# Own places in the stream of products for logits, transposes and value pairs, and a shared search whose end is cut in two

## The diff under test

Four things change. In `prompt`, which lists the attention of blocks 2 to 7, a piece of logits, a piece of transposes and a pair of values were one group and are now groups of their own, and the two query low halves of the first block too. The longer lists go over the same number of places. The last part of a shared search is divided into two events, `low` and `exact`, and the events of B2's search (`late`) are spread over the first 66 groups of attention instead of one to each of the first groups. The zeroing of the query low halves goes from VectorE (in `queries`) to GpSimd, which writes the whole tiles ahead of time and signals with a semaphore. In detail:

```diff
@@ -201,13 +201,13 @@
             tr = [("ptr", *one, i) for i in range(len(page_groups(one[0])))] if one else []
             pv = [("pv", *units[i]) for i in (s - 3, s - 2)] if s > 2 and s % 2 else []
             if s == 0:
-                groups += [[("qb", now[0], 0), ("qb", now[0], 1)], [("ql", now[0], 0), ("ql", now[0], 1)], []]
+                groups += [[("qb", now[0], 0), ("qb", now[0], 1)], [("ql", now[0], 0)], [("ql", now[0], 1)]]
             elif now and now[1] == 4 and now[0] + 1 in blocks:
                 groups += [[("qb", now[0] + 1, 0)], [("ql", now[0] + 1, 0)]]
             elif now and now[1] == 0:
                 groups += [[("qb", now[0], 1)], [("ql", now[0], 1)]]
             for i in range(max(len(qk), len(tr), 1)):
-                groups.append(qk[i:i + 1] + (pv if i == 0 else []) + tr[i:i + 1])
+                groups += ([pv] if pv and i == 0 else []) + [qk[i:i + 1], tr[i:i + 1]]
         return groups
 
     def samples(self):
@@ -305,14 +305,15 @@
 
         first = self.two_chunks(1, range(FT - 2))
         units = self.prompt(BLOCKS[1])[1:]
-        chosen = lambda name: [[("exact", name)], [("room", name)]] + [[(step, b)] for b in SEARCH[name] for step in ("ties", "pick")]
-        side = [[("bt", "B1", j)] for j in range(EARLY, 32)] + chosen("B1")[:4]
+        chosen = lambda name: [[("low", name)], [("exact", name)], [("room", name)]] + [[(step, b)] for b in SEARCH[name] for step in ("ties", "pick")]
+        side = [[("bt", "B1", j)] for j in range(EARLY, 32)] + chosen("B1")[:5]
         side[-2] += [("qb", 4, 0), ("qb", 4, 1)]
         late = [[("bt", "B2", j)] for j in range(32)] + chosen("B2")
         late[4:4] = [[("ties", 5)]]
         late[8:8] = [[("pick", 5)]]
-        for i, g in enumerate(units):
-            side.append((late[i] if i < len(late) else []) + g)
+        for i, g in enumerate(late):
+            units[i * 66 // len(late)].extend(g)
+        side += units
         ev += weave(first, side + [[]] + mixed(1), 1, -6)
 
         ev += self.out_proj(1)
@@ -618,6 +619,7 @@
         v_t, v_copied, masks_ready = sem("v_t"), sem("v_copied"), sem("masks_ready")
         top_step, smask_ready = sem("top_step"), sem("smask_ready")
         s_cand_ready, s_signs_added, b_cand_ready, b_signs_added = sem("s_cand_ready"), sem("s_signs_added"), sem("b_cand_ready"), sem("b_signs_added")
+        q_zero = sem("q_zero")
         q_hi_done, q_ready, qs_step, qs_ready = sem("q_hi_done"), sem("q_ready"), sem("qs_step"), sem("qs_ready")
         qk_done, smax_done, max_step, nb_done, exp_done, ri_done = sem("qk_done"), sem("smax_done"), sem("max_step"), sem("nb_done"), sem("exp_done"), sem("ri_done")
         tr_done, pt_done, pv_done, inv_done, o_done = sem("tr_done"), sem("pt_done"), sem("pv_done"), sem("inv_done"), sem("o_done")
@@ -830,6 +832,16 @@
                 last.then_inc(qs_ready, 1)
                 pool.wait_ge(qs_ready, 1)
 
+            def blank_queries(b, half):
+                if b in (0, 4) and half == 0:
+                    g = group(b)
+                    if b == 0:
+                        pool.wait_ge(smask_ready, 1)
+                    pool.wait_ge(prod_done, last_in[g] + 1)
+                    for s in range(2):
+                        last = g_.memset(qb_lo[g][s][:, :, :, :].bitcast(f32), 0.0)
+                    last.then_inc(q_zero, 1)
+
             def mix(g, j):
                 pool.wait_ge(mix_hi, 8 * g + 2 * j + 2)
                 g_.tensor_tensor(xn_lo[g][:, 4 + j, :], convf[g][:, j, :], xn_hi[g][:, 4 + j, :].bitcast(f32), ALU.subtract).then_inc(mixc_ready, 1)
@@ -841,7 +853,7 @@
                 last.then_inc(pe_ready, 1)
 
             does = {"begin": begin, "sp": split, "scale": scale, "sil": pad, "qs": sample_queries,
-                    "mix": mix, "pe": embed}
+                    "qb": blank_queries, "mix": mix, "pe": embed}
             for e in events:
                 if e[0] in does:
                     does[e[0]](*e[1:])
@@ -1355,10 +1367,12 @@
                 v.tensor_scalar(level, both, level, None, ALU.bitwise_xor)
                 dve.drain()
 
+            def lowest_level(name):
+                shared_choice(name, 31)
+                lowest_dropped(b_cands, b_drops, b_extra)
+
             def exact_level(name):
                 b = SEARCH[name][1]
-                shared_choice(name, 31)
-                lowest_dropped(b_cands, b_drops, b_extra)
                 v.tensor_scalar(hits_of(name, 31)[b][:, :], sc(b), b_extra[:, 2:3], None, ALU.is_ge, ALU.add, accum_out=b_extra[:, 1:2])
                 dve.drain()
                 v.tensor_scalar(drop[:, 1:2], b_extra[:, 1:2], TOPK - 0.5, -1.0, ALU.is_ge, ALU.mult)
@@ -1496,10 +1510,7 @@
             def queries(b, half):
                 g = group(b)
                 dve.wait_ge(q_hi_done, n("qb", b, half))
-                if b in (0, 4) and half == 0:
-                    for s in range(2):
-                        for h in range(2):
-                            v.memset(qb_lo[g][s][64 - 64 * h:128 - 64 * h, h, :, :].bitcast(f32), 0.0)
+                dve.wait_ge(q_zero, g + 1)
                 for h in range(2):
                     rows = slice(64 * h, 64 * h + 64)
                     last = v.tensor_tensor(qb_lo[g][half][rows, h, :, :], attn[g][rows, 2 * half:2 * half + 2, lcol(b):lcol(b) + 128],
@@ -1575,7 +1586,7 @@
 
             does = {"begin": begin, "ql": queries, "sq": square, "sums": sums, "scale": scale, "p": product, "d": add,
                     "iw": head_weights, "prep": prepare, "wm": head_matrix, "isc": index_scores, "bt": threshold_bit,
-                    "exact": exact_level, "room": places_left, "ties": number_ties, "pick": choose, "st": sample_bit, "sties": sample_choice, "qk": logits, "ptr": inverse,
+                    "low": lowest_level, "exact": exact_level, "room": places_left, "ties": number_ties, "pick": choose, "st": sample_bit, "sties": sample_choice, "qk": logits, "ptr": inverse,
                     "pv": attended, "kq": sample_logits, "vp": sample_part, "vf": sample_share, "vo": sample_out, "mix": mix}
             for e in events:
                 if e[0] in does:
```

## The program it belongs to

```python
def indexer_select(iq, iw, ik, qpos, topk):              # topk = 256
    logits = jnp.einsum('bthd,bld->bthl', iq, ik) * (IDX_DIM ** -0.5)
    score = jnp.einsum('bth,bthl->btl', iw * (N_IDX_HEADS ** -0.5), jax.nn.relu(logits))
    adm = jnp.arange(ik.shape[1])[None, :] <= qpos[:, None]
    _, idx = lax.top_k(jnp.where(adm[None], score, -jnp.inf), topk)
    return idx, idx <= qpos[None, :, None]

def gqa_attend(q, k_sel, v_sel, valid):                  # 8 query heads, 2 key heads, dim 64
    s = jnp.where(valid, jnp.einsum('btngd,btknd->btngk', qg, k_sel) * (HEAD_DIM ** -0.5), -jnp.inf)
    return jnp.einsum('btngk,btknd->btngd', jax.nn.softmax(s, axis=-1), v_sel)

def decoder_layer(x, pe, mixer, ...):
    x = x + 0.5 * swiglu(rms_norm(x, g_ffn1), w1_gate, w1_up, w1_down)      # 1024 -> 2816 -> 1024
    mixed, state = mixer(rms_norm(x, g_mix) @ w_in)     # 512 columns attention, 512 a short gated convolution
    x = x + mixed @ w_out
    x = x + 0.5 * swiglu(rms_norm(x, g_ffn2), w2_gate, w2_up, w2_down)
    gate = jax.nn.sigmoid(rms_norm(x, g_ple) @ w_ple_gate)
    return x + gate * (pe @ w_ple_proj), state
```

## Baseline

| | |
|---|---|
| time, median of 3 runs | 2473.66 us (2472.79 to 2482.37) |
| profiled execution, its own time | 2474.76 us |
| its span in the profile | 2473.0 us |
| TensorE busy (matmuls) | 2353.7 us, 95% |
| VectorE busy | 1196.4 us, 48% |
| ScalarE busy | 1077.6 us, 44% |
| GpSimd busy | 913.4 us, 37% |
| mean granted TensorE clock | 0.989 of full speed |

### Profiler output for the unedited kernel

The page is one execution under the profiler, slowest core; times in us unless marked ns, Lnnn a source line. Parts: engine busy times, 40 slices in busy tenths (PEclk is TensorE's granted clock), DMA queues, the critical chain, the costliest instruction groups (busy, mean ns, idle before and its releaser), DMA issues.

```text
span 2473.0 us, 39625 instructions
## 1 busy us (share of the span) xinstructions
PE 2353.7 (95%) x14790; PEld 2064.6 (83%) x14790; DVE 1196.4 (48%) x3033; ACT 1077.6 (44%) x1794; POOL 913.4 (37%) x449
## 2 busy tenths in 40 slices
PE   6999999998999999999999988889999999999998
PEld 6999999866976677778977987889998988888887
DVE  3232322543777666654466676664442323322444
ACT  4222222653554454464463547755542333322432
POOL 5334343323444222233543332222234445544440
PEclk9999999999999999999999999999999999999999
DMA  5243345564655766423322221111123232332222
GB/s 190 92 124 102 102 128 164 183 216 141 203 173 181 216 183 182 142 77 114 112 88 77 78 69 52 56 56 65 56 69 113 76 111 95 103 103 93 94 77 82
DMA packets 162242, 286.84 MB, mean 116 GB/s; under 512 B 16129, under 2 KB 102402, under 8 KB 157954
## 3 DMA queue, kind: packets, MB, share of 16 engines
q1 hardware_dynamic: 159360, 280.58, 35.3%
q10 hardware_dynamic: 2690, 3.72, 0.4%
HBM read 273.90 MB, written 52.29 MB: 132 GB/s over the span
## 4 chain that ended last, share of the span: by engine, by line
PE 76%; DVE 10%; ACT 5%; issue 3%; DMA 2%; DVEq 2%; POOL 1%; ACTq 0%; SPq 0%
PE ps L1591 23%; PE ps L1593 22%; PE ps L1592 22%; PE ps L1811 1%; PE ps L1793 1%; PE ps L1833 1%; PE ps L1861 1%; DMA raw<-in_w_gu 1%; ACT w_hi L881 1%; DMA idxp<-idx_flat 1%; DVE hits L1298 1%; POOL d_lo L807 1%; PE ps L1726 1%; PE ps L1739 1%; ACT L926 1%
## 5 line engine op out<-in xcount | busy, mean ns | idle before, releaser
L807 POOL TENSOR_TENSOR w_lo<-raw,w_hi 128x1024 fp32r<-128x1024 f32 x250 | 601.9, 2408 | 1013.1 <-ACT w_hi L881 1012.5
L1591 PE MATMUL ps<-xna_hi,w_hi 128*128 128x288 f32 x2000 | 600.2, 300 | 15.7 <-DVE xna_lo L1118 5.1
L1592 PE MATMUL ps<-xna_lo,w_hi 128*128 128x288 f32 x2000 | 592.6, 296 | 0.0
L1593 PE MATMUL ps<-xna_hi,w_lo 128*128 128x288 f32 x2000 | 592.6, 296 | 0.0
L1591 PEld LDWEIGHTS ps<-xna_hi,w_hi 128*128 128x128 f32 x2000 | 379.2, 190 | 28.8 <-issue 12.8
L1591 PE MATMUL ps<-xnb_hi,w_hi 128*128 128x512 f32 x1000 | 399.4, 399 | 0.0
L1593 PE MATMUL ps<-xnb_hi,w_lo 128*128 128x512 f32 x1000 | 390.7, 391 | 0.0
L1592 PE MATMUL ps<-xnb_lo,w_hi 128*128 128x512 f32 x1000 | 390.0, 390 | 0.0
L1592 PEld LDWEIGHTS ps<-xna_lo,w_hi 128*128 128x128 f32 x2000 | 379.1, 190 | 0.3
L1593 PEld LDWEIGHTS ps<-xna_hi,w_lo 128*128 128x128 f32 x2000 | 378.7, 189 | 0.0
L807 POOL TENSOR_TENSOR d_lo<-raw,d_hi 128x1024 fp32r<-128x1024 f32 x90 | 218.6, 2429 | 424.1 <-ACT d_hi L881 424.0
(11 more groups left out here) (312 smaller groups left out, 3423.5 us busy)
## 6 DMA issues: line engine op xcount, KB each, us to landing
raw<-in_w_gu SPq DMA_DIRECT2D x176, 512.0 KB, 3.5
raw<-in_w_d SPq DMA_DIRECT2D x88, 512.0 KB, 3.5
raw<-in_w_ring SPq DMA_DIRECT2D x74, 512.0 KB, 3.5
kv_flat<-in_vk_pages SPq DMA_DIRECT2D x256, 128.0 KB, 3.2
pages<-kv_flat SPq DMA_DIRECT2D x64, 512.0 KB, 5.3
idx_flat<-in_idx_pages SPq DMA_DIRECT2D x256, 32.0 KB, 2.4
idxp<-idx_flat SPq DMA_DIRECT2D x8, 1024.0 KB, 7.0
x_spill<-xa SPq DMA_DIRECT2D x4, 576.0 KB, 4.4
```

The source lines that it names most:

```text
L807: g_.tensor_tensor(lo[slot][:, :, :], raw[l % 2][:, :, :], hi[slot][:, :, :].bitcast(f32), ALU.subtract).then_inc(lo_done, 1)
L1591: mm(out, shi, mhi, start=first, stop=False)
L1592: mm(out, shi, mlo, start=False, stop=False)
L1593: return mm(out, slo, mhi, start=False, stop=last)
```

## Timing with the edit

The edit cost 2.3% of the run time.

| | before | after |
|---|---|---|
| time, median | 2473.3 us (2472.79 to 2482.37) | 2533.13 us (2527.64 to 2536.67) |
| ratio, 95% interval | | 1.0232 (1.0216 to 1.0248) |
| span of the profiled execution | 2473.0 us | 2534.9 us |
| TensorE busy, matmuls | 2353.7 us, 14790 | 2371.0 us, 14790 |
| mean granted TensorE clock | 0.989 | 0.981 |

The account below looks back on a forecast made before the run. TensorE was taken to bound the kernel, losing time to other engines mainly in the second feed-forward; search +17, attention waits -12, samples +3, blocks 2 and 3 -4 gave +4 us, 2478 us, range 2452 to 2498.

Parts of the forecast that it names:

- the compressed search costs time: Second feed-forward: 29 steps finishing the first shared search get 22 places instead of 36, some 17 us of new TensorE waiting.
- the sum: Whole kernel: +17 (search) - 12 (attention waits) + 3 (samples) - 4 (blocks 2 and 3) = +4 us.
- the sample stretch loses 3 us: First feed-forward: sample stretch packed closer, 137 groups instead of 111 on 112 places, about 3 us lost.
- blocks 2 and 3 give 4 back: First feed-forward, behind the samples: blocks 2 and 3 are spread wider and return about 4 us.
- logits, transposes and values further apart give back 12 us: Second feed-forward: wider spacing gives back about 12 of 30.7 us in three TensorE waits, mostly the attention ones.
- blanking on GpSimd and the divided search end are small: Query low halves: work is hardly removed, blanking them on GpSimd is about 1 us; no separate figure for the search end.
- The way to the other side: Dense stretch: if waits are collisions, not VectorE load, search costs almost nothing, 25 us go, 2450 us; faster had chance 0.30.

## Afterwards

### Why the prediction was wrong

The prediction was 2478 us with a range of 2452 to 2498, and the kernel took 2533.13 us, 2.3% more than before. The main cause of the measured outcome is that the longer list of groups took places in the stream of products away from the samples and from the first shared search, and these did not run faster by as much as the products taken from them: the samples were 4.8 us quicker for 27 us of products less, the search 17 us for 26. With logits, values and transposes in one group as before and empty groups in the place of the others, the kernel took 2520.08 us, 1.0187 of the kernel before (1.0167 to 1.0206). The second cause is the new place of the values, right behind their transposes.

**That the compressed search costs time: right in sign and mechanism, but its 17 us were too much for the search itself, and what follows the search lost where the sum had a gain.** The first shared search got 22 places instead of 36. With the new places alone, its last bit came 159.7 us after the mark between the two halves, the first transpose of the head weights of group `b` (1439.5 - 1279.8), instead of 176.7 us (1436.1 - 1259.4): 17 us sooner. But TensorE was busy for 144.86 us up to there instead of 171.15, 26 us of products less, so it stood idle for 14.8 us instead of 5.6. That is 9 us for the search. Of the 14.8, 8.2 us are one wait for the low halves of the first down weights, which lasted 2.0 us before. In the changed kernel it is the same 8.2 us: ScalarE began the high half of the second tile at 1434.64 us, between counts of the search, GpSimd had the low half at 1438.11, and the product started at 1438.16. A step of the search took 2.1 us there and not the 2.4 us that the prediction estimated; by its own figures 29 steps, 0.7 us too long each, would have cost 20 us, not 17. All that follows the first half became 23.8 us longer, so some 14 us lie behind the search's last bit. While the second search ran, the granted clock was 0.90 with the new places alone (1439.5 to 1612.2 us) instead of 0.97 (1436.1 to 1617.7); the spread of the second search and the attention behind it were not measured apart.

**That the sample stretch loses 3 us and blocks 2 and 3 give 4 back: mis-sized.** With the new places alone the first half lost 20.4 us. It is the same mechanism as in the search, and the prediction had worked it out for the one list and not for the other. The samples got 65 places instead of 79; they took 256.6 us instead of 261.4 in the changed kernel, and TensorE stood idle for 20.2 us of that stretch instead of 4.7. With the old places given back and the division kept, it was 4 us again. TensorE's busy share there before, 255.27 of 260 us, says only that the samples were just covered by products, not that they would shrink with them. What bounds the samples' own time was not isolated.

**That logits, transposes and values further apart give back 12 us: wrong in sign.** With the division whole, but the samples and searches on the places that they had before, the kernel took 2510.86 us, 1.0134 (1.0113 to 1.0154), so the division alone costs. The prediction counted places between pieces of one kind and overlooked that the order had changed too: the values did not move away from their transposes but towards them. Before, the values stood behind the next logits, at least a whole group after the transposes whose copies they read, 1.0 place in the first feed-forward and 1.3 in the second; after, they stand in the very next group, about 0.8 of a place on, ahead of those logits. TensorE comes to them while ScalarE, in the order of the same list, still has query halves, an exponential and a weight split ahead of the copy: one such wait lasted 3.60 us, in 1.84 us of which ScalarE itself waited for VectorE. With the values put back behind the logits, and two groups behind their transposes, the logits and transposes still apart, it took 2480.88 us, 1.0027 (1.0015 to 1.0038). So the loss of the division is the values' place; logits and transposes apart cost next to nothing and gave nothing. With the values alone ahead of the logits, but two groups behind the transposes, it took 2493.07 us, 1.0080 (1.0064 to 1.0097): more distance means less waiting, and the logits between spare the rest.

**That blanking on GpSimd and the divided search end are small: right.** Alone they gave 2479.12 us, 1.0024 (1.0011 to 1.0038).

**The way to the other side did not come.** The prediction allowed for the waits being collisions of neighbouring pieces that go away with distance, for 2450 us. From 1350 to 1900 us, the wait for VectorE's additions of down products was 15.1 us before and 18.3 after, that for the turned probabilities 8.1 and 8.4, that of the logits 7.5 and 7.3.

**The parts do not add up.** About 45 us for the places alone and 36 us for the division alone make 81, and the changed kernel lost 60. So on the new places the division cost some 15 us. There the attention itself has more places, and the values stand about 0.8 of a place behind their transposes in both feed-forwards; in the run with the old places they stand 0.5 and 0.6 behind them. That the wider spacing spares a part of the second cause fits, but was not tried by itself.

TensorE's busy time rose from 2353.7 to 2371.0 us with the same 14790 matmuls, so its busy share, 95% before and 94% after, hides part of a loss of 2.3%. The Trainium skill, page "Trainium Kernel Development and Optimization", section "Performance Expectations", calls matmul busy time a bad metric for how close a kernel is to roofline, because matmuls are pipelined. The trace of the run with the division on the old places agrees: matmuls of 512 columns are busy for 0.39 us each there and start 0.23 us apart. The lower granted clock adds to the busy time as well.

### What to carry to other kernels

Where side work is laid evenly over the places of a main stream, dividing one part of it takes places from every other part: work out the new pace of each neighbour, and ask whether that neighbour runs faster with fewer products between its steps or only leaves TensorE empty. A consumer that stands apart in the list needs more distance from its producer, not just a place of its own: look at what the engine in between has ahead of the copy. When two effects are tangled in one edit, empty groups (new places, old company) and shares (old places, new company) take them apart in two runs.

### What the runs showed of the hardware

A wait costs more than itself. In the run with the division on the old places, TensorE stood idle for 3.60 us ahead of a pair of values. Its matmuls of 512 columns started 0.23 us apart ahead of this wait (1106.48, 1106.71), and 0.43 us apart behind it (1118.40, 1118.82, 1119.25). The granted clock was 1.00 from 1106 to 1112 us and 0.51 from 1116 to 1121, which is TensorE's lower level, 1.2 GHz. From 1121 to 1125 us it was 1.00 again, and a matmul that started at 1121.62 was followed 0.23 us later by the next:

```profile
1121.62 0.39 PE L1607 MATMUL ps<-xnb_lo,w_hi 128*128 128x512 f32 x1
1121.85 0.39 PE L1608 MATMUL ps<-xnb_hi,w_lo 128*128 128x512 f32 x1
```

The mean granted clock of the changed kernel was 0.981 over 2534.9 us, of the kernel before 0.989 over 2473.0 us. The missing shares, 0.019 x 2534.9 = 48 us and 0.011 x 2473.0 = 27 us, differ by 21 us; that is an upper estimate of what the clock took on top of the waits, since it counts low-clock time in which TensorE stood idle too.

ScalarE changed its function table more often with the pieces on other places: all its table loads, at 1283 ns each, were 93 before and 107 after, of which those ahead of the attention's exponential were, before,

```profile
L1036 ACT ACT_TABLE_LOAD x25 | 32.1, 1283 | 0.4
```

and after,

```profile
L1048 ACT ACT_TABLE_LOAD x37 | 47.5, 1283 | 0.7
```

The run with the new places and the old groups had 107 as well, that with the old places and the new groups 99, and that with only the blanking and the divided search end 97, so most of it comes with the places. A load can lie on the path: in the run with the old places and the new groups, one of 1.28 us (from 1126.25 us) stood ahead of an exponential and of the copy that released a pair of values at 1128.93 us, after TensorE had stood idle for 3.40 us. How much of the 14 x 1.283 = 18 us of ScalarE lay on the path altogether was not tried.
